# The low halves of the mixer's first weight block, made on GpSimd instead of VectorE

## The chip, the cores and the metric

The kernel runs on one core of one Trainium2 chip. The metric is the time of one execution on the device, in microseconds (us); smaller is better. The core has five engines that matter here: TensorE (PE in the profile; its weight loads are PEld), VectorE (DVE), ScalarE (ACT), GpSimd (POOL) and SyncE (SP), which issues nearly all DMA transfers. They run on their own instruction streams and meet through semaphores.

## What is computed

The reference is a small network of two blocks on 256 tokens of width 2048, in float32:

```python
def reference(x, ...):
    x = first_block(x, ...)      # pool mixer, MLP, dilated attention, MLP; a LayerNorm after each
    return second_block(x, ...)  # SSM and latent attention side by side, then a convolved FFN

# the passage that matters here: the end of first_block, the start of second_block
x = layer_norm(ALPHA * x + sqrelu_mlp(x, mlp_w_up[1], mlp_w_down[1]), ln_mlp_g[1], ln_mlp_b[1])
hn = _rmsnorm(x, attn_norm_w)
proj = hn @ w_in                 # 2048 -> 1856; u, c_q, c_kv, k_pe are cut from it
```

`layer_norm` takes mean and variance over the 2048 features of a token, `_rmsnorm` the mean square over them. `w_in` is the mixer's first matrix; its first 512 columns are the first weight block of the mixer.

## The kernel before

**Precision.** Every float32 matmul is made of three faster ones: a weight w is split into a high half whi (w rounded to the type fp32r) and a low half wlo = w - whi, the activations likewise into xhi and xlo, and the products whi\*xhi, whi\*xlo and wlo\*xhi are added in PSUM. So each weight that comes from memory costs two passes outside TensorE: ScalarE copies `raw` to `whi` (`hi1`, L614, the instruction is L618), and VectorE subtracts (`lo1`, L1241, the instruction is L1244).

**Weights.** They come in chunks of 128 partitions x 2048 columns (1 MB) through four slots s = 0 to 3 of `raw`, `whi` and `wlo`; four chunks are a quad, and quads are counted through the whole program by `QUAD` (the mixer's first is `QUAD["mixer"]`). Three semaphores that only count upwards keep the order: `hi_ready` (one up per high half), `lo_ready` (one up per low half) and `chunk_used` (one up when TensorE is done with a chunk). SP loads a slot again when the low half of the chunk before it is done (`load`, L491: the wait is on `lo_ready`); ScalarE makes the high half when the load has landed and TensorE is done with the slot's last chunk; TensorE starts on a chunk's low half when `lo_ready` has reached its count (`chunk`, L2238). As `lo_ready` is one count for all slots, low halves are made in the order of the chunks.

**The passage from the second MLP to the mixer.** Each engine's order is written out by hand. `resid` holds the running activations by token: two halves tt = 0, 1 of 128 tokens (on the partitions), each of four blocks nb of 512 features. `y_x`, `xhi` and `xlo` hold them turned, with the features on the partitions, in four pieces p of 512 features for each tt. The steps are:

- VectorE adds the MLP's last sums from PSUM to `resid` (`add_half`, L1288) and takes statistics (L1297, closed by L1310), applies the LayerNorm with `gain_block` (L1765, instruction L1767) and `bias_block` (L1770, instruction L1772), four blocks each for tt = 0 and then for tt = 1. Each block is one `scalar_tensor_tensor` over 128x512 whose two inputs, `resid` and a row of gains or biases, lie in SBUF.
- ScalarE squares and sums the rows once the four bias blocks of a tt are done (`row_squares`, L960, instruction L963), and takes the root (L968). For tt = 0 it also makes `xn`, the normalised rows (L976), after VectorE's reciprocal (L1792); for tt = 1 VectorE does (`normalise`, L1324, instruction L1330).
- TensorE turns `xn` by transposes (`turn_x`, L2406, instruction L2413); ScalarE scales a turned piece and makes its high half (`x_piece`, L656, instructions L667 and L672); VectorE makes its low half (`x_low`, L1335, instruction L1339).
- TensorE's `rows_mixed` (L2307, called at L2725) is the mixer's first product, in 512 columns. For tt = 0 it takes the pieces p = 0 to 3 with the weights' high halves (L2319 with xhi, L2322 with xlo), with the transposes of tt = 1 between p = 2 and p = 3; then, per slot, the low half for tt = 0 (L2328), the high half for tt = 1 and the low half of the slot before for tt = 1.

In ScalarE's order the four high halves of the mixer's first quad stand between these steps: slots 0 and 1 before `row_squares(0)`, slot 2 after `x_piece` 1 of tt = 0, slot 3 after the root for tt = 1. In VectorE's order (L1774 to L1817) the low halves stand thus: `lo1(q, 0)` (L1806) behind the last bias block of tt = 1 and ahead of `x_low` of piece 2, `lo1(q, 1)` (L1811) behind `x_low` of piece 3, `lo1(q, 2)` (L1813) and `lo1(q, 3)` (L1815) behind the next two `x_low`. After them VectorE goes on with the low halves of the mixer's second quad (`lo_mixer(4, 8)`, L1905).

**GpSimd.** It has the windowed sums of the pool mixer at the start (L2118, additions of 128x1024), then tables for the SSM, whose last step raises `powers_ready` (L2197). After that it waits for ScalarE's copies of the SSM's drive (`state_copied`, L2202) and does a quarter of the scan; later some sums of squares.

Of the kernel before, what the change touches and what calls it, by code (L numbers as in the profile page):

```python
# [13 lines left out]
F32 = mybir.dt.float32  # L14
F32R = mybir.dt.float32r
I32 = mybir.dt.int32
ALU = mybir.AluOpType
# [10 lines left out]
SLOTS = 4  # L28
CW = 2048
# [22 lines left out]
QUAD, N_QUADS = {}, 0  # L52
# [117 lines left out]
def build(nc, x_t, x_rows, gain_rows, weights, ssm_compact, ssm_skip, features, consts, dist_table, ssm_lam, positions, out):  # L170
    with ExitStack() as ctx:
        def sem(name):
            return ctx.enter_context(nc.semaphore(name))

        def sb(name, shape, dt=F32, scope=ctx):
            return scope.enter_context(nc.sbuf_tensor(name, shape, dt))
# [30 lines left out]
        raw = sb("raw", [P, SLOTS, CW])  # L207
        whi = sb("whi", [P, SLOTS, CW], F32R)
        wlo = sb("wlo", [P, SLOTS, CW], F32R)
# [126 lines left out]
        hi_ready, lo_ready, chunk_used = sem("hi_ready"), sem("lo_ready"), sem("chunk_used")  # L336
        x_landed = [sem(f"x_landed{i}") for i in range(4)]
        piece_landed = [sem(f"piece_landed{i}") for i in range(4)]
        quarter_used = sem("quarter_used")
        piece_hi, piece_lo, next_landed = sem("piece_hi"), sem("piece_lo"), [sem(f"next_landed{i}") for i in range(3)]  # L340
        const_landed, feat_landed, dist_landed, lam_landed, out_landed = sem("const_landed"), sem("feat_landed"), sem("dist_landed"), sem("lam_landed"), sem("out_landed")
        ones_ready = sem("ones_ready")
# [51 lines left out]
        def fill_bank(kind, nb):  # L394

            n = FILL[kind, nb]
            return 0 if n == 5 else 2 if n >= 6 and n % 2 == 0 else 6
# [5 lines left out]
        def row_block(a, tt, nb):  # L403

            return a[:, tt, 512 * nb:512 * nb + 512]
# [73 lines left out]
        def copy_y(op, hf, n, rest, low=None):  # L479


            a, k = n // 4, n % 4
            banks, tiles = (slice(4, 6), slice(0, 4)) if hf == 0 else (slice(6, 7), slice(4, 6)) if (rest if low is None else low) else (slice(7, 8), slice(6, 8))
            src = ps[32 * k:32 * k + 32, banks, :].rearrange("p n (c a x) -> p (n c) a x", c=2, a=4)[:, :, a].rearrange(
                "p c (j b) -> p c j b", j=ROUND)
            dst = y_mix[32 * a:32 * a + 32, tiles, :].rearrange("p c (b j k) -> p c k j b", j=ROUND, k=STEP)[:, :, k]
            return op(dst, src, *rest)
# [750 lines left out]
        def _(dve):  # L1238
            step = Steps(dve, dve_steps)

            def lo1(q, s, width=CW):  # L1241

                dve.wait_ge(hi_ready, q * SLOTS + (s + 1))
                dve.tensor_tensor(wlo[:, s, 0:width], raw[:, s, 0:width], whi[:, s, 0:width].bitcast(F32),  # L1244
                                  ALU.subtract).then_inc(lo_ready, 1)
# [89 lines left out]
            def x_low(name, y, tt, p):  # L1335

                dve.wait_ge(norm_hi, LO0[name] + 4 * tt + p + 1)
                o = slice(4 * p, 4 * p + 4), slice(tt * P, tt * P + P)
                dve.tensor_tensor(xlo[:, o[0], o[1]], y[:, p], xhi[:, o[0], o[1]].bitcast(F32), ALU.subtract).then_inc(norm_lo, 1)  # L1339
# [43 lines left out]
            def mlp_tail(name):  # L1383
                q = QUAD[name] + 2 * (FF // HID) - 1
                return [(nb, (4 + nb, 4 + nb), (q, nb), TAIL[name] + nb + 1) for nb in range(4)]
# [133 lines left out]
            for p in range(1, 4):  # L1519
                x_low_first(p)  # L1520
                c = slice(512 * p, 512 * p + 512)
# [7 lines left out]
            for p in range(2):  # L1529
                c = slice(512 * p, 512 * p + 512)  # L1530
# [127 lines left out]
            q, u = QUAD["pool_out"], UNITS["pool_out"]  # L1658
# [93 lines left out]
            q, u = QUAD["attn_out"], UNITS["attn_out"]  # L1752
# [17 lines left out]
            def bias_block(tt, nb):  # L1770
                r = row_block(resid, tt, nb)
                dve.scalar_tensor_tensor(out=r, in0=r, scalar=row_rstd[:, tt:tt + 1], in1=row["mlp1_b"][:, 512 * nb:512 * nb + 512],  # L1772
                                         op0=ALU.mult, op1=ALU.add).then_inc(rows_biased, 1)
            q, base = QUAD["mixer"], UNITS["mlp1"] + 120  # L1774
            last = mlp_tail("mlp1")
            dve.wait_ge(rows_landed["mlp1"], 32)
# [8 lines left out]
            for nb in range(4):  # L1785
                bias_block(0, nb)
# [16 lines left out]
            x_low("attn2", y_x, 0, 1)  # L1803
            bias_block(1, 2)
            bias_block(1, 3)
            lo1(q, 0)  # L1806
            x_low("attn2", y_x, 0, 2)
            dve.wait_ge(rows_biased, 8)
            normalise("attn2", 1)
            x_low("attn2", y_x, 0, 3)  # L1810
            lo1(q, 1)  # L1811
            x_low("attn2", y_x, 1, 0)
            lo1(q, 2)  # L1813
            x_low("attn2", y_x, 1, 1)
            lo1(q, 3)  # L1815
            x_low("attn2", y_x, 1, 2)
            x_low("attn2", y_x, 1, 3)  # L1817

            def lo_mixer(i0, i1):
# [116 lines left out]
            for n in range(8, 16):  # L1936
                ins = copy_y(dve.tensor_copy, 1, n, ())
# [37 lines left out]
            for nb in range(2):  # L1975
# [3 lines left out]
                for tt in range(2):  # L1979
                    r = row_block(resid, tt, nb)  # L1980
                    ins = dve.scalar_tensor_tensor(out=r, in0=ps[:, fill_bank("out_mla", nb) + tt, :], scalar=mla_rstd[:, tt:tt + 1], in1=r,
                                                   op0=ALU.mult, op1=ALU.add)
# [95 lines left out]
            q, base = q0 + 3 * n - 1, UNITS["ffn"] + 8 * (n - 1)  # L2078
# [24 lines left out]
        def _(pool):  # L2103
# [88 lines left out]
            for n in range(2, 4):  # L2192
# [2 lines left out]
                step(pool.tensor_scalar(hop[:, n, 2, :], hop[:, n, 1, :], -1.0, None, ALU.mult))  # L2195
                step.settle()
            pool.sem_inc(powers_ready, 1)  # L2197

            rest = 16 - SCAN_DVE
            for hf in range(2):  # L2200
# [17 lines left out]
            for h in range(N_HEADS):  # L2218
# [4 lines left out]
                if h:  # L2223
                    ins = pool.tensor_tensor(mla_sum[:], mla_sum[:], mla_square[:], ALU.add)
# [847 lines left out]
```

## Time and profile before

| | us |
|---|---|
| median of 3 runs | 3159.53 (3159.43 to 3160.76) |
| the profiled execution, its own time | 3161.17 |
| its span, first to last instruction | 3159.3 |
| TensorE busy | 3134.1 (99% of the span) |
| VectorE busy | 2028.3 (64%) |
| ScalarE busy | 1839.1 (58%) |
| GpSimd busy | 439.8 (14%) |
| mean granted TensorE clock | 0.998 of full speed |

How to read it: the span is 1.9 us shorter than the time of the same execution. The timeline is counted from the span's start. The views used below are the chain of waits (the work that ended last, followed back from the end, each piece with its start, its share and what it was), the timelines of single engines (start, duration, engine, line of the kernel, operation, output and inputs, shape; in square brackets the idle time just before and what ended it), and windows (the busy time of each engine in a stretch, with the granted clock). In a timeline instructions of one kind in a row are merged (x4), and their duration is that of all of them. An instruction's duration holds the time that it stands for a resource after its semaphores have let it go.

### The profile page before, as it was taken

The numbers are of one execution on the slowest core, as the hardware profiler recorded it, in microseconds if no ns is written. First come the engines' busy times: TensorE is split into PE (matmuls) and PEld (weight loads), VectorE is DVE, ScalarE is ACT, GpSimd is POOL, SyncE is SP. The second block draws the span as 40 slices with busy tenths as digits, with TensorE's granted clock in tenths as the row PEclk, the third lists the DMA queues.
The fourth block names the chain that finished last, engine by engine and source line by source line (L and its number), as shares of the span: only waits on it lengthen the run. The fifth ranks groups of instructions, "written<-read, shape, count | busy, mean of one in ns | idle before, by whom it ended". The sixth has DMA issues, their size and how long they took to land.

```text
span 3159.3 us, 42185 instructions
## 1 busy us (share of the span) xinstructions
PE 3134.1 (99%) x15746; PEld 2685.5 (85%) x15746; DVE 2028.3 (64%) x1839; ACT 1839.1 (58%) x2427; POOL 439.8 (14%) x562
## 2 busy tenths in 40 slices
PE   9999999999999999999999999999999999999998
PEld 9988888888889999988888888879988888888887
DVE  6776665555665554657555656577866766666767
ACT  5457667666773433446555455555654866666655
POOL 2112443344451000000000000004230000000000
PEclk9999999999999999999999999999999999999999
DMA  8556665566555544446555555536345545545453
GB/s 312 187 198 214 218 208 201 207 213 211 207 181 181 201 155 167 180 171 266 190 189 192 199 191 194 193 139 245 142 149 189 215 172 220 189 174 209 182 205 118
DMA packets 119673, 614.19 MB, mean 194 GB/s; under 512 B 13472, under 2 KB 42272, under 8 KB 53152
## 3 DMA queue, kind: packets, MB, share of 16 engines
q1 hardware_dynamic: 97280, 598.77, 52.2%
q10 hardware_dynamic: 22304, 14.16, 1.5%
q8 instruction: 64, 1.05, 0.1%
q14 instruction: 25, 0.20, 0.0%
HBM read 600.30 MB, written 12.58 MB: 194 GB/s over the span
## 4 chain that ended last, share of the span: by engine, by line
PE 95%; DVE 2%; ACT 1%; DMA 1%; issue 0%; SPq 0%; ACTq 0%; DVEq 0%
PE ps L2388 24%; PE ps L2390 23%; PE ps L2389 23%; PE ps L2259 6%; PE ps L2266 3%; PE ps L2242 2%; PE ps L2243 2%; PE ps L2244 2%; PE ps L2573 1%; PE ps L2574 1%; PE ps L2572 1%; PE ps L2287 1%; PE ps L2293 1%; DMA raw<-weights 1%; DVE wlo L1244 1%; PE ps L2461 0%
## 5 line engine op out<-in xcount | busy, mean ns | idle before, releaser
L1244 DVE TENSOR_TENSOR wlo<-raw,whi 128x2048 fp32r<-128x2048 f32 (+2 forms) x564 | 1237.6, 2205 | 676.4 <-ACT whi L618 674.0
L618 ACT ACTIVATE whi<-raw 128x2048 fp32r<-128x2048 f32 (+2 forms) x564 | 1025.5, 1832 | 1071.2 <-PE ps L2390 746.0
L2388 PE MATMUL ps<-whi,x_pair 128*128 128x512 f32 x1760 | 684.7, 389 | 0.0
L2389 PE MATMUL ps<-wlo,x_pair 128*128 128x512 f32 x1760 | 684.7, 389 | 0.0
L2390 PE MATMUL ps<-whi,x_pair 128*128 128x512 f32 x1760 | 684.6, 389 | 0.0
L2388 PE MATMUL ps<-whi,hid_hi 128*128 128x512 f32 x1280 | 499.3, 390 | 0.0
L2389 PE MATMUL ps<-wlo,hid_hi 128*128 128x512 f32 x1280 | 498.0, 389 | 0.0
L2390 PE MATMUL ps<-whi,hid_lo 128*128 128x512 f32 x1280 | 498.0, 389 | 0.0
L2390 PEld LDWEIGHTS ps<-whi,x_pair 128*128 128x128 f32 x1760 | 330.4, 188 | 68.6
L2389 PEld LDWEIGHTS ps<-wlo,x_pair 128*128 128x128 f32 x1760 | 330.4, 188 | 68.5
L2388 PEld LDWEIGHTS ps<-whi,x_pair 128*128 128x128 f32 x1760 | 330.4, 188 | 68.4
L2390 PEld LDWEIGHTS ps<-whi,hid_lo 128*128 128x128 f32 x1280 | 240.3, 188 | 49.9
L2388 PEld LDWEIGHTS ps<-whi,hid_hi 128*128 128x128 f32 x1280 | 240.4, 188 | 49.8 <-issue 0.4
L2389 PEld LDWEIGHTS ps<-wlo,hid_hi 128*128 128x128 f32 x1280 | 240.4, 188 | 49.3
L1282 DVE TENSOR_TENSOR resid<-resid,ps 128x1024 f32<-128x1024 f32 x165 | 200.8, 1217 | 101.2 <-PE ps L2390 100.8
L690 ACT ACTIVATE hid<-up_turns 32x256 f32<-32x256 f32 x512 | 212.9, 416 | 6.1 <-DVE up_turns L1419 0.5
L2259 PE MATMUL ps<-x_pair,whi 128*128 128x512 f32 x768 | 184.5, 392 | 0.0
L420 POOL TENSOR_TENSOR scan_room<-state,hop 128x64 f32<-128x64 f32 (+3 forms) x20 | 10.0, 499 | 1216.1 <-ACT state L1019 1214.5
L2259 PEld LDWEIGHTS ps<-x_pair,whi 128*128 128x128 f32 x768 | 141.4, 188 | 27.5
L2001 DVE SCALAR_TENSOR_TENSOR conv<-up_sum,feat,conv 128x255 f32<-128x255 f32 (+1 forms) x176 | 73.3, 480 | 86.9 <-ACT conv L1187 82.8
L1718 DVE TENSOR_REDUCE qk_t<-ps 128x256 f32<-128x512 f32 x48 | 33.2, 692 | 127.2 <-PE ps L2266 127.2
L2242 PE MATMUL ps<-x_pair,whi 128*128 128x256 f32 x368 | 104.5, 284 | 0.8 <-DVE wlo L1537 0.8
(404 smaller groups left out, 3994.0 us busy)
## 6 DMA issues: line engine op xcount, KB each, us to landing
raw<-weights SPq DMA_DIRECT2D x513, 1024.0 KB, 4.8
raw<-weights SPq DMA_DIRECT2D x32, 768.0 KB, 4.2
read_tab<-read_tables SPq DMA_DIRECT2D x2, 3072.0 KB, 10.7
raw<-weights SPq DMA_DIRECT2D x8, 640.0 KB, 7.9
read_tables<-c_wide ACTq DMA_DIRECT2D x32, 128.0 KB, 1.9
drive_tables<-drive_out ACTq DMA_DIRECT2D x16, 256.0 KB, 3.6
drive_tab<-drive_tables SPq DMA_DIRECT2D x4, 1024.0 KB, 8.7
x_in<-x_t SPq DMA_DIRECT2D x4, 512.0 KB, 9.1
```

Of the source, the lines that this page charges most:

```text
L618: act.activation(whi[:, s, 0:width], raw[:, s, 0:width], ACT.Copy).then_inc(hi_ready, 1)
L690: ins = act.activation(to, src, func)
L1244: dve.tensor_tensor(wlo[:, s, 0:width], raw[:, s, 0:width], whi[:, s, 0:width].bitcast(F32), ALU.subtract).then_inc(lo_ready, 1)
L1282: return dve.tensor_tensor(r, r, ps[:, bank:bank + 2, :], ALU.add).then_inc(sem_, n)
L2001: ins = dve.scalar_tensor_tensor(out=o, in0=up_sum[:, half_, nt, 0:T - lag], scalar=fcol("ffn_conv_w_2", i + tap * (2 * FF2 // P)), in1=o, ...
L2242: pe.matmul(o, w_hi, x_hi, start=first, stop=False)
L2243: pe.matmul(o, w_hi, x_lo, start=False, stop=False)
L2259: ins = pe.matmul(o, whi[:, s, c], x_pair[:, k].rearrange("p h t -> p (h t)"), start=k == 0, stop=False)
L2266: ins = pe.matmul(o[:, 0:T], wlo[:, s, c], xhi[:, k, :], start=False, stop=k == DT - 1)
L2388: pe.matmul(o, xh[:, k, t], whi[:, s, c], start=first and j == 0, stop=False)
L2389: pe.matmul(o, xh[:, k, t], wlo[:, s, c], start=False, stop=False)
L2390: ins = pe.matmul(o, xl[:, k, t], whi[:, s, c], start=False, stop=last and j == 3)
```

## The change

The four `lo1(q, s)` of the mixer's first quad leave VectorE's order. GpSimd makes these low halves in two pieces of 1024 columns each, behind its tables and ahead of its share of the scan, each slot when its high half is ready. It raises a semaphore of its own, `mixer_lo`, once per slot. VectorE waits for that count and raises `lo_ready` in its place (`lo_other`), at four places in its order: slots 0 and 1 behind `x_low` of piece 3, slot 2 behind the second `x_low` of tt = 1, slot 3 behind the third.

```diff
@@ -336,7 +336,7 @@
-        quarter_used = sem("quarter_used")
+        quarter_used, mixer_lo = sem("quarter_used"), sem("mixer_lo")
@@ -1771,6 +1771,10 @@
+            def lo_other(s):
+
+                dve.wait_ge(mixer_lo, s + 1)
+                dve.sem_inc(lo_ready, 1)
             q, base = QUAD["mixer"], UNITS["mlp1"] + 120
@@ -1803,17 +1807,17 @@
             x_low("attn2", y_x, 0, 1)
             bias_block(1, 2)
             bias_block(1, 3)
-            lo1(q, 0)
             x_low("attn2", y_x, 0, 2)
             dve.wait_ge(rows_biased, 8)
             normalise("attn2", 1)
             x_low("attn2", y_x, 0, 3)
-            lo1(q, 1)
+            lo_other(0)
+            lo_other(1)
             x_low("attn2", y_x, 1, 0)
-            lo1(q, 2)
             x_low("attn2", y_x, 1, 1)
-            lo1(q, 3)
+            lo_other(2)
             x_low("attn2", y_x, 1, 2)
+            lo_other(3)
             x_low("attn2", y_x, 1, 3)
@@ -2195,6 +2199,12 @@
             pool.sem_inc(powers_ready, 1)
+
+            for s in range(SLOTS):
+                pool.wait_ge(hi_ready, QUAD["mixer"] * SLOTS + s + 1)
+                for c in (slice(0, 1024), slice(1024, CW)):
+                    ins = pool.tensor_tensor(wlo[:, s, c], raw[:, s, c], whi[:, s, c].bitcast(F32), ALU.subtract)
+                ins.then_inc(mixer_lo, 1)
 
             rest = 16 - SCAN_DVE
```

## Rows read from the trace of the kernel before

**Rows 1.** The page, part 4: shares of the span in the chain, by engine.
```profile
PE 95%; DVE 2%; ACT 1%; DMA 1%; issue 0%; SPq 0%; ACTq 0%; DVEq 0%
```

**Rows 2.** The chain of waits in order of time, 2106 to 2135 us: start, us, what.
```profile
2110.99 2.74 DVE resid L1772 x4
...
2126.25 2.02 ACT xn L963 x2
...
2132.13 1.21 PE ps L2319 x4
```

**Rows 3.** The timeline of VectorE, 2119 to 2141 us: start, us, instruction.
```profile
2122.68 0.16 DVE L1321 RECIPROCAL row_rstd<-row_std 128x1 f32<-128x1 f32 x1
...
2126.13 2.29 DVE L1244 TENSOR_TENSOR wlo<-raw,whi 128x2048 fp32r<-128x2048 f32 x1
2128.33 0.69 DVE L1339 TENSOR_TENSOR x_pair<-y_x,x_pair 128x512 fp32r<-128x512 f32 x1
```

**Rows 4.** The timeline of ScalarE, 2109 to 2143 us: the high halves.
```profile
2109.17 1.92 ACT L618 ACTIVATE whi<-raw 128x2048 fp32r<-128x2048 f32 x1 [0.74 <-PE ps L2390]
2111.89 1.92 ACT L618 ACTIVATE whi<-raw 128x2048 fp32r<-128x2048 f32 x1 [0.80 <-PE ps L2390]
2113.76 1.92 ACT L963 ACTIVATE xn<-resid 128x2048 f32<-128x2048 f32 x1
...
2122.51 1.90 ACT L618 ACTIVATE whi<-raw 128x2048 fp32r<-128x2048 f32 x1
...
2128.49 1.90 ACT L618 ACTIVATE whi<-raw 128x2048 fp32r<-128x2048 f32 x1
...
2140.74 1.92 ACT L618 ACTIVATE whi<-raw 128x2048 fp32r<-128x2048 f32 x1 [1.87 <-PE ps L2328]
```

**Rows 5.** The timeline of TensorE, 2116 to 2135 us.
```profile
2117.25 2.50 PE L2413 MATMUL ps<-const,xn 128*128 128x128 f32 x16
...
2129.07 1.20 PE L2322 MATMUL ps<-whi,x_pair 128*128 128x512 f32 x4 [1.73 <-DVE x_pair L1339]
```

**Rows 6.** The timeline of GpSimd, 37 to 46 us: additions of 128x1024.
```profile
39.33 1.91 POOL L2118 TENSOR_TENSOR win_a<-win_b 128x1024 f32<-128x1024 f32 x1
41.31 4.33 POOL L2118 TENSOR_TENSOR win_b<-win_a 128x1024 f32<-128x1024 f32 x1
```

**Rows 7.** The page, part 5: the scan's first line on GpSimd; idle before it, releaser.
```profile
L420 POOL TENSOR_TENSOR scan_room<-state,hop 128x64 f32<-128x64 f32 (+3 forms) x20 | 10.0, 499 | 1216.1 <-ACT state L1019 1214.5
```

**Rows 8.** The timeline of VectorE, 37 to 46 us.
```profile
40.10 3.28 DVE L1244 TENSOR_TENSOR wlo<-raw,whi 128x2048 fp32r<-128x2048 f32 x1 [4.57 <-ACT whi L618]
```

**Rows 9.** The timeline of GpSimd, 2332 to 2343 us: sums of squares.
```profile
2334.61 2.65 POOL L2224 TENSOR_TENSOR mla_sum<-mla_sum,mla_square 128x256 f32<-128x256 f32 x1
2337.34 2.54 POOL L2221 TENSOR_TENSOR mla_square<-mla_out 128x256 f32<-128x256 f32 x1
```

**Rows 10.** The timeline of VectorE, 2332 to 2343 us.
```profile
2334.21 5.21 DVE L1244 TENSOR_TENSOR wlo<-raw,whi 128x2048 fp32r<-128x2048 f32 x2 [0.84 <-ACT whi L618]
2339.34 1.69 DVE L1880 SCALAR_TENSOR_TENSOR ssm_lo<-y_mix,feat,ssm_hi 128x256 fp32r<-128x256 f32 x2
```

**Rows 11.** DMA issues, 2090 to 2200 us: count, size, median us to landing.
```profile
raw<-weights SPq DMA_DIRECT2D x15, 1024.0 KB, 7.4
```

**Rows 12.** The timeline of GpSimd, 933 to 941 us: tables of the SSM.
```profile
933.20 7.21 POOL L473 TENSOR_TENSOR pow_re<-pow_re,hop 128x32 f32<-128x32 f32 x1
```

**Rows 13.** The timeline of VectorE, 933 to 941 us: low halves of 1536 columns.
```profile
933.96 5.10 DVE L1244 TENSOR_TENSOR wlo<-raw,whi 128x1536 fp32r<-128x1536 f32 x3
```

**Rows 14.** The timeline of TensorE, 2337 to 2342 us.
```profile
2341.18 0.77 PE L2388 MATMUL ps<-whi,ssm_hi 128*128 128x512 f32 x1 [3.04 <-DVE ssm_lo L1880]
```

**Rows 15.** Windows: stretch, length, busy us of each engine, granted clock, DMA.
```profile
2338.00:2342.00 4.00, 0.96 (x4) 0.76 (x3) 3.97 (x6) 0.39 (x1) 3.76 (x4) 0.74 0.88 356
2342.00:2346.00 4.00, 4.00 (x10) 3.04 (x10) 1.84 (x6) 2.79 (x5) 3.61 (x6) 0.50 0.37 156
2346.00:2350.00 4.00, 4.00 (x19) 3.28 (x18) 1.60 (x1) 0.13 (x1) 2.81 (x2) 0.91 0.30 86
```

## The prediction

> **What bounds the kernel now.** I read the chain of waits first. 95% of it is TensorE [rows 1], so a change counts only where TensorE stands still. The change touches one such place: the passage from the second MLP to the mixer, 2106 to 2135 us. There the chain leaves TensorE and runs through VectorE: two groups of blocks of the LayerNorm (gain, then bias, L1767 and L1772) for the first 128 tokens, the same for the other 128 until 2126.2 us, then ScalarE's squares of the rows, and TensorE again at 2132.1 us [rows 2]. The reader is to see that between 2110.99 and 2126.25 us no instruction on that chain is a low half: it is all LayerNorm.
>
> The timeline of VectorE has the four low halves that go [rows 3]. The first runs at 2126.13 us, after the last bias block, for 2.29 us; three more of that length follow, each behind one of the next x_low. The timeline of ScalarE says when each high half is done, and so when GpSimd may begin: 2111.1, 2113.8, 2124.4 and 2130.4 us (start plus length) [rows 4]. The timeline of TensorE has transposes at 2117.25 us straight behind the last MLP matmuls, and a wait of 1.73 us at 2129.07 us [rows 5].
>
> **What goes.** 4 x 2.29 = 9.2 us of VectorE. I cost it at no gain. The first low half does delay x_low of piece 2 (2128.33 instead of 2126.2 us), for which TensorE waits those 1.73 us. But what is late next is the high half of the next piece: it is on ScalarE's chain from 2126.25 to 2132.1 us [rows 2], which starts from the last bias block, not from the low half. TensorE would only wait later, at the transposes and at 2132.1 us. From there it runs without a stop, and the other three low halves were in time. Bounds: 0 to 0.3 us gained (the reciprocal after x_low could start 0.3 us earlier).
>
> **What comes: eight GpSimd pieces.** A GpSimd tensor_tensor of 128x1024 f32 takes 1.90 us when nothing is in its way [rows 6]. Eight take 15.2 us of an engine that otherwise stands here: behind the new instructions is queued the scan, which waits 1214.5 us for ScalarE's copies in the mixer [rows 7]. So its own length is covered. What is not covered is VectorE: the rows show that the two don't read from SBUF side by side. VectorE's low half issued at 40.10 us took 3.28 instead of 2.29 us [rows 8]: it stood for 0.99 us, until 0.15 us before the end of the GpSimd piece at 39.33 us; and the piece of 41.31 us then took 4.33 us behind it [rows 6]. So a VectorE instruction with two inputs in SBUF that is caught behind a whole piece loses 1.90 - 0.15 = 1.75 us. At 2334 us the two take turns: two low halves take 5.21 us together, and two short instructions of 256 columns 1.69 us, with one GpSimd instruction let in at each boundary [rows 9, 10]. The bias and gain blocks and x_low have both inputs in SBUF, too; the additions from PSUM have one.
>
> Step by step with turns taken:
> - The first piece of slot 0 asks at 2111.2 us, while the first bias block runs. It gets in behind that block and holds up the second (1.75 us); the second piece holds up the third block, and the first piece of slot 1 the fourth. 3 x 1.75 = 5.25 us. The second piece of slot 1 runs under the additions from PSUM and costs nothing there; if these collide as well, 1.75 us more.
> - This is on the path: ScalarE's squares wait for the four bias blocks, the transposes at 2117.25 us for those squares. TensorE, out of MLP work at 2117 us, stands until 2117.25 + 5.25 = 2122.5 us.
> - Slot 2's high half is ready at 2124.4 + 5.25 us, in the same place as before relative to VectorE: during x_low of piece 1. Its two pieces hold up the last two bias blocks: 2 x 1.75 = 3.5 us, in the chain to 2132.1 us.
> - Slot 3's pieces meet the normalisation and x_low of piece 3, each of which has about 0.3 us less to wait for than before; I take 0, between 0 and 1.75 us.
> - VectorE's four waits with the counts: the first two stand behind x_low of piece 3, when slots 0 to 2 are long done; behind them are the x_low of the second half, with over 1 us to spare. 0 us.
> - SP's load of slot 0's next block goes with the count, from 2128.4 us to behind x_low of piece 3, some 4.5 us later relative to the rest. It lands in about 7.4 us [rows 11] and is wanted at 2140.74 us [rows 4]: 2133 + 7.4 = 2140.4, just covered. If not, under 2 us. The other loads move by less, the drive tables by nothing.
>
> **Sum**: 5.25 + 3.5 = 8.75 us, bounds 0 (no collision) and 6 x 1.75 = 10.5 us, before the clock. After 2132 us TensorE is the chain, so nothing gives this back.
>
> The Trainium skill, page "SBUF — State Buffer", section "Who interferes with whom", calls the port pair that VectorE and GpSimd share an exclusive lock, held for a whole instruction and won by whoever issues first. By that rule every piece that asks while a block runs goes next, and the sum is the one above; the row of 933.20 us below disagrees and gives 1.75 us. The page "GPSIMD Engine Reference" of the Trainium skill, section "Performance versus the Vector engine", gives 4497 ns for 2048 columns; an estimate from it is 2.25 us a piece and a sum of 10.5 us. The row has 1.90, which I use.
>
> **The rivals.**
> - *VectorE keeps the way in* (not slower). At 933.20 us a GpSimd instruction of 32 columns took 7.21 us [rows 12]: three low halves back to back (5.10 us from 933.96 us) went ahead of it [rows 13]. If the bias blocks do the same, GpSimd waits until 2113.7 us, runs three pieces under the additions, and its fourth gets in only at the reciprocal of 2122.68 us [rows 3], for one delay of 1.75 us; slot 2 waits past the last bias block. 3159.5 + 1.75 = 3161.3 us, no measurable change. Against it: the turns at 2334 us, with short instructions like these.
> - *Half and half*: one stretch takes turns, the other doesn't: +3.5 to +5.25 us, 3163.0 to 3164.8 us.
> - *The clock falls as well.* A stand of TensorE of 3.04 us before 2341.18 us [rows 14] was followed by granted clocks of 0.74, 0.50 and 0.91 in the three windows of 4 us around it [rows 15], that is (at twice the missing share) 2.1 + 4 + 0.7 = 6.8 us at 1.2 instead of 2.4 GHz, of which 5.5 us were work: 2.8 us lost. The stand at 2117 us would be 5.25 us and surely does the same, but the work behind it is sparse enough to hide it. A second one follows: x_low of piece 2 comes 3.5 us later for the pieces and 2.2 us earlier for the low half that went, so TensorE waits for it 1.73 + 3.5 - 2.2 = 3.0 us [rows 5], as long as the one that was followed by the lower clock. But four products (1.20 us) and 16 transposes (up to 2.50 us) [rows 5] come between it and the dense work, and at half the clock they may use up those 5.5 us. If the clock is low when the dense work starts, 3168.3 + 2.8 = 3171.1 us.
> - *No collision* (the pieces' reads fit beside the blocks): 3159.4 us. The waits in [rows 8, 10] speak against it.
>
> **How the numbers follow.** The profiled execution took 3161.17 us for a span of 3159.3 us, 1.6 us over the median 3159.53 us of the runs; I add to the median. Turns taken, clock full when it counts: 3159.5 + 8.75 = 3168.3 us, chance 0.40, the forecast. With the clock 3171.1 us, 0.20. VectorE keeps the way 0.22, half and half 0.10, no collision 0.06, something that gains, 0.02. 0.2% is 6.3 us, about what a measurement of this kernel tells from no change; a gain of so much would need all the idle time of TensorE in the passage, some 6 us. So slower 0.60, same 0.38, faster 0.02. The range goes from 3160.8 us, to take in most of the second case, to 3173.0 us, for slot 3 or the additions colliding.
>
> **What would show it.** In the changed profile: eight GpSimd tensor_tensor of 128x1024 between 2111 and 2145 us, several longer than 1.9 us; the four bias blocks of the first half taking some 8 us instead of 2.74; ScalarE's first squares at about 2119 us instead of 2113.76 [rows 4]; TensorE's first transposes at 2122.5 us and its dense work from about 2141 us instead of 2132.1; a granted clock under 1 near 2120 us. I am wrong if GpSimd's first piece waits until 2113.7 us while the bias blocks keep their length, if the pieces run beside unstretched blocks, or if the end of the kernel moves by less than the first dense matmul does.

## The result and the profile after

The changed kernel takes 3171.86 us (median of 6 runs, 3171.43 to 3172.71), the kernel before in the same session 3159.51 us: a ratio of 1.0039, 95% interval [1.0026, 1.0052]. It is slower by 12.4 us, more than the 0.2% that can be told from no change. The forecast of 3168.3 us had the sign and the mechanism; 3.6 us of size are missing from it. The two profiled executions lie nearer together (spans of 3169.0 and 3159.3 us), as the one of before took 1.7 us more than its median; so what follows compares the stage and not the spans.

The page of the changed kernel: its span, the shares of the chain by engine, and the group of the new instructions (busy, mean ns of one, idle before). Lines of the matmuls stand 10 further on in the code than in the rows of before.

```profile
span 3169.0 us, 42193 instructions
...
PE 96%; DVE 2%; ACT 1%; issue 0%; ACTq 0%; DVEq 0%
...
L2206 POOL TENSOR_TENSOR wlo<-raw,whi 128x1024 fp32r<-128x1024 f32 x8 | 21.7, 2740 | 1163.5 <-ACT whi L618 1163.5
```

TensorE is still nearly all of the chain [rows 1]. The eight pieces are there and took 2.74 us each on the average, where an undisturbed addition of the same size took 1.90 [rows 6]; the 2.74 us hold what a piece waits itself. The timeline of VectorE in the changed kernel shows who paid for it:

```profile
2110.26 9.12 DVE L1772 SCALAR_TENSOR_TENSOR resid<-resid,row_rstd,row_mlp_b 128x512 f32<-128x512 f32 x4
2119.30 0.68 DVE L1288 TENSOR_TENSOR resid<-resid,ps 128x512 f32<-128x512 f32 x1
...
2128.52 1.42 DVE L1772 SCALAR_TENSOR_TENSOR resid<-resid,row_rstd,row_mlp_b 128x512 f32<-128x512 f32 x2
...
2130.45 5.63 DVE L1772 SCALAR_TENSOR_TENSOR resid<-resid,row_rstd,row_mlp_b 128x512 f32<-128x512 f32 x2
...
2138.75 1.67 DVE L1330 TENSOR_SCALAR xn<-resid,row_rstd 128x512 f32<-128x512 f32 x4
2141.97 1.26 DVE L1339 TENSOR_TENSOR x_pair<-y_x,x_pair 128x512 fp32r<-128x512 f32 x1 [1.55 <-ACT x_pair L672]
```

The four bias blocks took 2.74 us before [rows 2] and take 9.12 now: 6.38 us more, 2.13 for each of three. The last two take 5.63 us, where the two ahead of them, while GpSimd had nothing to do, take 1.42: 4.21 more, 2.11 each. The addition from PSUM at 2119.30 us keeps its 0.68 us. The timeline of GpSimd has the pieces that stand against them:

```profile
2110.44 11.15 POOL L2206 TENSOR_TENSOR wlo<-raw,whi 128x1024 fp32r<-128x1024 f32 x4 [1150.17 <-ACT whi L618]
2130.12 5.41 POOL L2206 TENSOR_TENSOR wlo<-raw,whi 128x1024 fp32r<-128x1024 f32 x2 [8.53 <-ACT whi L618]
2140.33 5.17 POOL L2206 TENSOR_TENSOR wlo<-raw,whi 128x1024 fp32r<-128x1024 f32 x2 [4.79 <-ACT whi L618]
```

The first piece asks during the first bias block and gets in behind it; three of the first four pieces hold up a block each and the fourth lies under the additions. The next two hold up the last two blocks. ScalarE and then TensorE wait for these blocks. The timeline of ScalarE (squares of the rows, and the first high half of the next weight block), then that of TensorE:

```profile
2119.41 1.91 ACT L963 ACTIVATE xn<-resid 128x2048 f32<-128x2048 f32 x1 [6.33 <-DVE resid L1772]
...
2136.12 1.91 ACT L963 ACTIVATE xn<-resid 128x2048 f32<-128x2048 f32 x1 [4.38 <-DVE resid L1772]
...
2151.54 1.92 ACT L618 ACTIVATE whi<-raw 128x2048 fp32r<-128x2048 f32 x1 [2.81 <-PE ps L2338]
```

```profile
2122.89 3.62 PE L2423 MATMUL ps<-const,xn 128*128 128x128 f32 x16 [6.39 <-ACT xn L976]
...
2136.74 2.08 PE L2332 MATMUL ps<-whi,x_pair 128*128 128x512 f32 x4 [3.76 <-DVE x_pair L1339]
2139.38 3.65 PE L2423 MATMUL ps<-const,xn 128*128 128x128 f32 x16 [0.56 <-DVE xn L1330]
2142.68 1.50 PE L2329 MATMUL ps<-whi,x_pair 128*128 128x512 f32 x4
```

TensorE stands for 6.39 us ahead of the first transposes, where it had no wait [rows 5], and 3.76 us ahead of the low products of piece 2, where it had 1.73 [rows 5]. Its dense work begins at 2142.68 us, where it was 2132.13 [rows 2]. The windows of the changed kernel (stretch, length, busy us of PE, PEld, DVE, ACT and POOL, granted clock, DMA share, GB/s) show the clock fall in and behind both stands, to 0.50, that is 1.2 instead of 2.4 GHz:

```profile
2118.00:2122.00 4.00, 0.00 (x0) 0.00 (x0) 3.93 (x7) 2.30 (x3) 3.60 (x2) 0.69 0.00 0
2122.00:2126.00 4.00, 3.11 (x15) 3.11 (x16) 3.86 (x9) 3.85 (x9) 0.00 (x0) 0.50 0.00 0
...
2134.00:2138.00 4.00, 1.26 (x3) 1.07 (x4) 2.69 (x2) 1.88 (x2) 1.54 (x1) 0.82 0.00 0
2138.00:2142.00 4.00, 3.44 (x15) 2.74 (x15) 1.86 (x6) 3.94 (x10) 1.67 (x1) 0.50 0.02 4
```

**One measure for all runs.** The profiled executions begin the stage some tenths of a us apart, so I compare *the passage*: from the start of the first bias block on VectorE to the start of the last group of products with wlo (x8) on TensorE. Before it is 2110.99 to 2146.83 us, 35.84 us; changed it is 2110.26 to 2157.63 us, 47.37 us. The passage is 11.5 us longer, 10.6 of it the five held blocks. Of the 12.35 us between the medians the passage leaves 0.8 us that I can't place; the interval of the ratio is 8 us wide.

### The profile page after: what moved, and what is told of

It reads as the page before. It is cut to its first block, busy times and chain, and to the rows that moved or that the text cites. A ratio compares the mean times of both kernels' runs of the same rounds, so it can differ in the third digit from the quotient of the medians.

```text
span 3169.0 us, 42193 instructions
## 1 busy us (share of the span) xinstructions
PE 3136.8 (99%) x15746; PEld 2689.0 (85%) x15746; DVE 2032.6 (64%) x1835; ACT 1836.4 (58%) x2427; POOL 461.5 (15%) x570
## 3 DMA queue, kind: packets, MB, share of 16 engines
q8 instruction: 64, 1.05, 0.1%
## 4 chain that ended last, share of the span: by engine, by line
PE 96%; DVE 2%; ACT 1%; issue 0%; ACTq 0%; DVEq 0%
PE ps L2398 23%; PE ps L2400 23%; PE ps L2399 23%; PE ps L2269 6%; PE ps L2276 3%; PE ps L2252 2%; PE ps L2254 2%; PE ps L2253 2%; PE ps L2583 1%; PE ps L2582 1%; PE ps L2584 1%; PE ps L2297 1%; PE ps L2303 1%; DVE wlo L1244 1%; DVE resid L1772 1%; PE ps L2471 0%
## 5 line engine op out<-in xcount | busy, mean ns | idle before, releaser
L1244 DVE TENSOR_TENSOR wlo<-raw,whi 128x2048 fp32r<-128x2048 f32 (+1 forms) x560 | 1228.1, 2203 | 679.5 <-ACT whi L618 677.1
L2206 POOL TENSOR_TENSOR wlo<-raw,whi 128x1024 fp32r<-128x1024 f32 x8 | 21.7, 2740 | 1163.5 <-ACT whi L618 1163.5
```

## The experiments

The theory: VectorE and GpSimd take turns where both read SBUF, and each held VectorE instruction waits out one whole piece. The rivals: the order (the count and SP's load come later), the clock, a fixed price for each turn. One run also asks what the low halves were worth on VectorE. All edits are to the changed kernel unless said otherwise; "before" is the kernel before, run in the same session; it took from 3159.51 to 3160.69 us in them, so a forecast in absolute us is good to about 1 us. The ratio is taken within a session.

| kernel | us, median | before | ratio, 95% interval | passage, us |
|---|---|---|---|---|
| changed | 3171.86 | 3159.51 | 1.0039 [1.0026, 1.0052] | 47.37 |
| pieces only write | 3160.04 | 3160.69 | 0.9997 [0.9988, 1.0007] | 35.76 |
| no low halves | 3159.46 | 3160.69 | 0.9996 [0.9986, 1.0005] | 35.77 |
| pieces of 512 | 3165.96 | 3160.69 | 1.0016 [1.0006, 1.0026] | 41.66 |
| pieces of 2048 | 3175.38 | 3160.69 | 1.0045 [1.0028, 1.0062] | 51.25 |
| pieces that read once | 3165.35 | 3160.54 | 1.0015 [1.0006, 1.0024] | 41.62 |
| pieces behind the blocks | 3171.65 | 3160.54 | 1.0037 [1.0024, 1.0050] | 46.39 |
| slot 0 alone, late | 3159.77 | 3160.54 | 0.9997 [0.9988, 1.0006] | 35.79 |
| slots 0 and 1 alone | 3166.18 | 3160.31 | 1.0019 [1.0010, 1.0028] | 42.16 |
| slots 2 and 3 alone | 3167.47 | 3160.31 | 1.0021 [1.0012, 1.0030] | 42.86 |
| stands filled, first try | 3174.12 | 3160.54 | 1.0043 [1.0030, 1.0057] | 49.22 |
| stands filled | 3171.37 | 3160.31 | 1.0035 [1.0021, 1.0048] | 46.87 |
| slot 0 with an f32 output | 3171.95 | 3159.66 | 1.0038 [1.0024, 1.0052] | 46.87 |

### Pieces that only write

```diff
-                    ins = pool.tensor_tensor(wlo[:, s, c], raw[:, s, c], whi[:, s, c].bitcast(F32), ALU.subtract)
+                    ins = pool.memset(wlo[:, s, c].bitcast(F32), 0.0)
```

> GpSimd's eight pieces fill wlo with zeros instead of subtracting: same tile, same columns, same order, same semaphores, but no operand is read from SBUF (the subtraction of the first block's low halves is left out). Turns on SBUF reads (the theory): VectorE's bias blocks of the stretch from 2110 us go back from 9.12 to about 2.74 us for four, and from 7.05 to about 2.8 for the next four; the clock keeps its dips as before the change; 3159 to 3161 us. Order and counts (rival): the later count and the later load stay, so 3170 to 3172 us. Clock alone (rival): GpSimd is still busy, VectorE's blocks stay long or the wait of the transposes stays 6.4 us; about 3170 us.

The timelines of VectorE and of GpSimd in this kernel:

```profile
2110.68 2.74 DVE L1772 SCALAR_TENSOR_TENSOR resid<-resid,row_rstd,row_mlp_b 128x512 f32<-128x512 f32 x4
```

```profile
2110.83 1.85 POOL L2206 MEMSET wlo<- 128x1024 f32 x2 [1152.58 <-ACT whi L618]
```

GpSimd writes the same columns in the same order, beside the same blocks (2110.83 us lies inside them), and no block is stretched. Count, load and order are those of the changed kernel, and the loss is gone: it is the reading, not the order.

### No low halves at all

```diff
-            for s in range(SLOTS):
-                pool.wait_ge(hi_ready, QUAD["mixer"] * SLOTS + s + 1)
...
-                ins.then_inc(mixer_lo, 1)
...
-                dve.wait_ge(mixer_lo, s + 1)
+                dve.wait_ge(hi_ready, QUAD["mixer"] * SLOTS + s + 1)
```

> GpSimd does nothing in this stage; VectorE passes the count on after the high halves, at the same place in its program as in the changed kernel; the first block's low halves are left out. Turns (the theory): four bias blocks 2.74 us again, 3159.0 to 3160 us, the time of the kernel before, as the four low halves that VectorE no longer takes were not on the path. If those halves had been on the path, removing them shows as 3150 to 3157. Order and counts (rival): 3170 to 3172, since the place of the count in VectorE's program is that of the changed kernel.

The passage is 35.77 us against 35.84: the 9.2 us of VectorE that the change removes were worth 0.07 us. No way of making these halves elsewhere can gain more.

### The length of a piece

```diff
-                for c in (slice(0, 1024), slice(1024, CW)):
+                for c in [slice(k, k + 512) for k in range(0, CW, 512)]:
```

> The same subtraction in sixteen pieces of 512 columns instead of eight of 1024. Turns with a price by length (the theory): a held block waits 1.05 us instead of 2.1; three held in the first stretch give 3.2 us, two or three in the second 2.1 to 3.2, half a us of clock: 3165 to 3167 us. A fixed price per turn (rival): as many blocks held at 2.1 us each, 3171 to 3173. If every gap between two blocks lets a piece in, more blocks meet a piece in the second stretch (four at 1.05), up to 3168.

The other way, one piece of 2048 columns for a slot:

```diff
-                for c in (slice(0, 1024), slice(1024, CW)):
+                for c in (slice(0, CW),):
```

> The same subtraction in four pieces of 2048 columns, one for a slot. Turns with a price by length (the theory): a held block waits about 4.35 us; two meet one in the first stretch (slots 0 and 1, the latter only if its high half is there in time) and one in the second: three are 13 us, plus about 1 us of clock, 3173 us; if only two are met, 8.7 and 1, 3169. A fixed price per turn (rival): three turns of 2.1 us, 3165 to 3166.

The first four bias blocks, in the timeline of VectorE with pieces of 512 and then of 2048 columns:

```profile
2110.61 5.85 DVE L1772 SCALAR_TENSOR_TENSOR resid<-resid,row_rstd,row_mlp_b 128x512 f32<-128x512 f32 x4
...
2127.71 3.46 DVE L1772 SCALAR_TENSOR_TENSOR resid<-resid,row_rstd,row_mlp_b 128x512 f32<-128x512 f32 x2
```

```profile
2110.20 11.35 DVE L1772 SCALAR_TENSOR_TENSOR resid<-resid,row_rstd,row_mlp_b 128x512 f32<-128x512 f32 x4
...
2132.62 5.70 DVE L1772 SCALAR_TENSOR_TENSOR resid<-resid,row_rstd,row_mlp_b 128x512 f32<-128x512 f32 x2
```

Against 2.74 and 1.41 us without a collision, three blocks lose 3.11 us and two lose 2.05 with pieces of 512 (1.04 and 1.02 each); two lose 8.61 us and one 4.29 with pieces of 2048 (4.30 each). With 2.13 for 1024 that is 2.0 to 2.1 ns for each column, and nothing fixed for a turn. The fixed price falls: it gave 3171 to 3173 us for 512 and 3165 to 3166 for 2048, and the order came out the other way round. The number of held bias blocks hardly grows with the number of pieces (three with 2048 columns, five with 1024 and with 512), since one piece is let in at each boundary between VectorE's instructions; so shorter pieces lose less. The run with 2048 is 2.4 us over the 3173 us that I expected (0.7 us when both are counted from their kernel before, 14.7 instead of 14 us): its x_low of piece 3 is held as well (three x_low take 4.65 us at 2144 us), and TensorE waits 1.31 us for it.

### One operand instead of two

```diff
-                    ins = pool.tensor_tensor(wlo[:, s, c], raw[:, s, c], whi[:, s, c].bitcast(F32), ALU.subtract)
+                    ins = pool.tensor_copy(wlo[:, s, c], raw[:, s, c])
```

> GpSimd copies raw to wlo in the same eight pieces instead of subtracting: one operand read from SBUF instead of two, the same output (the subtraction of the first block's low halves is left out). If GpSimd holds VectorE only by its second read: bias blocks 2.74 us, 3159.3 to 3160.5 us. If any read of GpSimd's takes a turn: each held block loses about the length of the copy, which the traces so far don't show (a piece of zeros took 0.93 us); with 0.9 to 1.1 us, three in the first stretch and two in the second give 4.5 to 5.5 us: 3164 to 3165.

VectorE, then GpSimd, in this kernel:

```profile
2110.43 5.08 DVE L1772 SCALAR_TENSOR_TENSOR resid<-resid,row_rstd,row_mlp_b 128x512 f32<-128x512 f32 x4
```

```profile
2110.60 5.82 POOL L2206 CAST wlo<-raw 128x1024 fp32r<-128x1024 f32 x4 [1150.44 <-ACT whi L618]
...
2133.79 2.03 POOL L2206 CAST wlo<-raw 128x1024 fp32r<-128x1024 f32 x2 [4.77 <-ACT whi L618]
```

TensorE's first dense products:

```profile
2136.16 2.06 PE L2329 MATMUL ps<-whi,x_pair 128*128 128x512 f32 x4
2138.01 1.51 PE L2332 MATMUL ps<-whi,x_pair 128*128 128x512 f32 x4
```

A single read of GpSimd's is enough for a turn. Three blocks lose 2.34 us, 0.78 each, less than the 1.0 us that a copy takes when it is hardly disturbed (2.03 for two). I had put 0.9 to 1.1 us for it; the time of 3165.35 us came out just above the bounds all the same, because the clock fell again (0.50 in the window from 2134 us). The five held blocks are 3.9 us of the 5.8 by which the passage grew; the other 1.9 lie where the clock was low, in the second transposes (3.65 us) and in the first dense products (2.06 and 1.51 us, where they took 1.21 and 1.09 before). No run took the clock out of this kernel, so these 1.9 us are read off and not tested.

The Trainium skill, page "SBUF — State Buffer", section "Who interferes with whom", says that a VectorE instruction with two inputs in SBUF collides with a GpSimd instruction that reads SBUF and not with one that only writes. The traces agree on both: 2.74 us beside the zeros, 5.08 beside the copies.

### The same pieces behind the bias blocks

```diff
             for s in range(SLOTS):
                 pool.wait_ge(hi_ready, QUAD["mixer"] * SLOTS + s + 1)
+                if s in (0, 2):
+                    pool.wait_ge(rows_biased, 4 if s == 0 else 8)
```

> All eight pieces stay on GpSimd, but slot 0's wait for the first four bias blocks and slot 2's for all eight. Turns (the theory): the four bias blocks of 2110 us take 2.74 us again (6.4 us back) and the last two 1.41 us (4.2 us back). Slot 0's pieces run under the additions from PSUM at no cost; of slot 1's, one or two meet gain blocks, at 2.1 us each; slots 2 and 3 meet the normalisation, which reads one operand, and x_low of the second half, 0 to 2 us of it on the path. 3161.5 to 3166 us. Rival (what counts is that GpSimd does the work at all, or that the count comes late): no better than 3170.

The forecast for this run failed: 3171.65 us, no better than the changed kernel. Its timeline of VectorE says why, and it isn't the rival's reason:

```profile
2119.23 4.89 DVE L1767 SCALAR_TENSOR_TENSOR resid<-resid,row_mv,row_mlp_g 128x512 f32<-128x512 f32 x2
...
2128.09 1.41 DVE L1772 SCALAR_TENSOR_TENSOR resid<-resid,row_rstd,row_mlp_b 128x512 f32<-128x512 f32 x2
...
2132.16 7.97 DVE L1330 TENSOR_SCALAR xn<-resid,row_rstd 128x512 f32<-128x512 f32 x4
```

The bias blocks are short again, as expected. But two gain blocks lose 3.48 us (4.89 instead of 1.41), and the four instructions of the normalisation take 7.97 us instead of 1.67: three of them lose 2.1 us each. Together 9.8 us, nearly the 10.6 that was saved. The normalisation reads a single operand from SBUF, and I had taken it to be safe. So the number of SBUF operands alone doesn't decide. The additions from PSUM and the statistics, which read one operand from SBUF as well, are not held, and the normalisation is; it is also the quickest of them, 1.67 us for 2048 columns where four bias blocks take 2.74. The section of the Trainium skill named above lists tensor_scalar among the VectorE operations that can enter a faster mode in which they use the shared ports too; the 7.97 us agree with it.

### Slot 0 alone, behind the first bias blocks

```diff
-            for s in range(SLOTS):
+            for s in range(1):
                 pool.wait_ge(hi_ready, QUAD["mixer"] * SLOTS + s + 1)
+                pool.wait_ge(rows_biased, 4)
...
-            lo_other(1)
+            lo1(q, 1)
```

(Slots 2 and 3 go back to VectorE in the same way.)

> GpSimd takes slot 0 alone, in two pieces behind the first four bias blocks; VectorE takes slots 1 to 3 where it took them before. Turns (the theory): both pieces run under the additions from PSUM and the statistics, bias blocks 2.74 and 1.41 us, and the four low halves were off the path, so 3159.3 to 3160.5 us, the time of the kernel before and no better. If the second piece still runs when the first gain block is issued, that block loses up to 2.1 us: 3161.6. Rival (GpSimd beside VectorE costs in any place): 2 x 2.1 us and the clock, 3164 to 3165.

GpSimd, then VectorE, in this kernel:

```profile
2113.26 4.77 POOL L2207 TENSOR_TENSOR wlo<-raw,whi 128x1024 fp32r<-128x1024 f32 x2 [1153.12 <-ACT whi L618]
```

```profile
2113.02 0.68 DVE L1288 TENSOR_TENSOR resid<-resid,ps 128x512 f32<-128x512 f32 x1
...
2118.77 1.42 DVE L1767 SCALAR_TENSOR_TENSOR resid<-resid,row_mv,row_mlp_g 128x512 f32<-128x512 f32 x2
```

Both pieces fit under the additions and statistics, and nothing is lost: the passage is 35.79 us. They show, too, what a subtraction of this size takes when VectorE doesn't hold it up: 4.77 us for two, 2.39 each. Where GpSimd works decides, not that it works. It is the best version with work on GpSimd, and its time can't be told from the kernel before.

### Each half of the change alone

Slots 0 and 1 on GpSimd, 2 and 3 back on VectorE; then the other way round (with the low halves on VectorE where they stood before; in the second kernel VectorE also waits for its own two counts ahead of slot 2's, which cost no idle time):

```diff
-            for s in range(SLOTS):
+            for s in range(2):
```

```diff
-            for s in range(SLOTS):
+            for s in range(2, SLOTS):
```

> Half of the change: GpSimd takes slots 0 and 1, VectorE slots 2 and 3 where it took them before. Turns (the theory): the first four bias blocks take 9.1 us, the next ones 2.8 us; 6.4 us for three turns, 0 to 1 us for the clock: 3166 to 3167 us. Rival (the two stretches hide each other, so that undoing one changes little): 3170 or more; rival (a loss in one place only, the second): 3160.

> The other half: GpSimd takes slots 2 and 3, VectorE slots 0 and 1 where it took them before. Turns (the theory): the first four bias blocks take 2.74 us, the last two 5.6 us; 4.2 us for two turns, 0 to 1.5 us for the clock: 3163.7 to 3165.5 us, and with the other half (over the kernel before) the whole of the change's 12.3 us within 1.5 us. Rival (the second stretch is covered by TensorE's own waits): 3159.5 to 3161.

The first half costs 6.3 us of passage (42.16 against 35.84), as expected: three held blocks, 6.38 us. The second came out at 7.0 us, over the expected 4.2 to 5.7. Its timelines of VectorE and TensorE, and a window of it:

```profile
2124.57 5.63 DVE L1772 SCALAR_TENSOR_TENSOR resid<-resid,row_rstd,row_mlp_b 128x512 f32<-128x512 f32 x2
2130.12 2.28 DVE L1244 TENSOR_TENSOR wlo<-raw,whi 128x2048 fp32r<-128x2048 f32 x1
...
2137.47 4.48 DVE L1244 TENSOR_TENSOR wlo<-raw,whi 128x2048 fp32r<-128x2048 f32 x1
```

```profile
2133.06 2.07 PE L2333 MATMUL ps<-whi,x_pair 128*128 128x512 f32 x4 [5.96 <-DVE x_pair L1339]
2134.93 3.24 PE L2424 MATMUL ps<-const,xn 128*128 128x128 f32 x16
2137.93 1.19 PE L2330 MATMUL ps<-whi,x_pair 128*128 128x512 f32 x4
...
2142.61 1.20 PE L2333 MATMUL ps<-whi,x_pair 128*128 128x512 f32 x4 [0.75 <-DVE x_pair L1339]
```

```profile
2134.00:2138.00 4.00, 4.00 (x20) 3.62 (x18) 2.70 (x4) 3.90 (x12) 3.56 (x2) 0.54 0.56 233
```

The two held blocks cost 4.22 us, as in the changed kernel. The first low half that I left on VectorE still stands between the late blocks and x_low of piece 2, so TensorE waited 5.96 us for it. Behind this stand the clock was low (0.54), and from the low products of piece 2 to the dense work TensorE took 4.87 us (2133.06 to 2137.93) instead of 3.06 (2129.07 to 2132.13): 1.8 us. The last 1.0 us lies in the dense work, where the second low half was held itself (4.48 instead of 2.29 us) and TensorE waited 0.75 us for the x_low behind it. In us of passage the halves don't quite add up (13.3 against 11.5), since the second differs from the change by more than its slots; by the medians they come to 13.0 against 12.35, within the 1.5 us that I had allowed.

### The clock by itself

The first try put 44 small products of ones into TensorE's first stand and 26 into the second:

```diff
+            for _ in range(44):
+                pe.matmul(ps[:, 1, 0:P], ones[:], ones[:], start=True, stop=True)
             turn_x("attn2", xn, 0)
```

> The changed kernel with 44 small products of ones (into a PSUM bank not in use) ahead of the first transposes and 26 ahead of the low products of piece 2, so that TensorE doesn't stand there. Turns with a small share for the clock (the theory): the bias blocks stay at 9.1 and 7.05 us, the granted clock stays near 1 from 2118 to 2142 us, the second 16 transposes take 1.9 instead of 3.65 us and the end moves by 0.5 to 1.2 us: 3170.6 to 3171.4 us. Rival (the clock is the main part of the loss): 3163 to 3168. If the small products don't keep the clock up, no change: 3171.9.

They ran for 9.99 us and pushed the transposes to 2126.5 us; this run missed its forecast and says nothing of the clock's price. With 26 and 15 instead:

```diff
-            for _ in range(44):
+            for _ in range(26):
...
-                        for _ in range(26):
+                        for _ in range(15):
                             pe.matmul(ps[:, 0, 0:P], ones[:], ones[:], start=True, stop=True)
```

> As the kernel with the filled stand, but with products that fit it: that one's took 0.227 us each, not half as long as supposed, ran 3.6 us past the first stand, and so said nothing of the clock's price. Now 26 ahead of the first transposes (5.9 us of a stand of 6.4) and 15 ahead of the low products of piece 2 (3.4 us of 3.8). Small share for the clock (the theory): bias blocks as long as in the changed kernel, granted clock near 1 throughout, second transposes 1.9 instead of 3.65 us, the end earlier by 0.5 to 1.2 us: 3170.6 to 3171.4 us. Clock as main part (rival): 3163 to 3168.

The timeline of TensorE in this kernel, and its windows:

```profile
2139.40 1.94 PE L2426 MATMUL ps<-const,xn 128*128 128x128 f32 x16 [1.43 <-DVE xn L1330]
2142.01 1.20 PE L2329 MATMUL ps<-whi,x_pair 128*128 128x512 f32 x4 [0.67 <-ACT x_pair L672]
2143.32 1.19 PE L2335 MATMUL ps<-whi,x_pair 128*128 128x512 f32 x4
```

```profile
2122.00:2126.00 4.00, 2.82 (x19) 1.80 (x18) 3.86 (x9) 3.83 (x9) 0.00 (x0) 1.00 0.00 0
...
2138.00:2142.00 4.00, 1.94 (x16) 1.73 (x16) 1.85 (x6) 3.94 (x10) 1.66 (x1) 1.00 0.00 0
```

The clock stays at 1.00, the second transposes take 1.94 instead of 3.65 us, and the passage is 0.50 us shorter (46.87 against 47.37). At full clock TensorE waits 0.67 us for ScalarE's x_pair instead. So the clock's price in the changed kernel is about half a us, and no finer figure can be read: the kernel with an f32 output (the next experiment) has both stands unfilled and its clock at 0.50 in the window from 2138 us, and its passage is 46.87 us too, so two executions with the clock down differ by as much as the filled stands gave back. That the clock is the main part of the loss is ruled out. The bias blocks are as long as in the changed kernel (9.12 and 5.63 us), so the collisions don't hang on TensorE.

### The price of a turn

```diff
+                    o = probe[:, c] if s == 0 else wlo[:, s, c]
-                    ins = pool.tensor_tensor(wlo[:, s, c], raw[:, s, c], whi[:, s, c].bitcast(F32), ALU.subtract)
+                    ins = pool.tensor_tensor(o, raw[:, s, c], whi[:, s, c].bitcast(F32), ALU.subtract)
```

(`probe` is a room of 128x2048 f32 that nothing else uses at that time.)

> The changed kernel, but slot 0's two pieces write their result as f32 into a room of their own (slot 0's low halves of the first block are left out); the other six write fp32r as before. The question is why a held block lost 2.13 us where the forecast had 1.75, taken from additions of 128x1024 with an f32 output. If the output's type sets the price: the second and third bias block lose 1.75 us, the fourth 2.13, the first four blocks take 8.4 us instead of 9.12, and the time is 3171.1 us. If not (a subtraction of this length takes 2.13 us whatever it writes): 9.12 us again, 3171.9 us.

VectorE, then GpSimd, in this kernel:

```profile
2110.57 9.12 DVE L1773 SCALAR_TENSOR_TENSOR resid<-resid,row_rstd,row_mlp_b 128x512 f32<-128x512 f32 x4
```

```profile
2110.76 5.64 POOL L2208 TENSOR_TENSOR probe<-raw,whi 128x1024 f32<-128x1024 f32 x2 [1150.19 <-ACT whi L619]
2116.35 5.56 POOL L2208 TENSOR_TENSOR wlo<-raw,whi 128x1024 fp32r<-128x1024 f32 x2
```

9.12 us again: the type of the output isn't it. What the runs do show is the length of a piece that nothing holds up: 2.39 us for the subtraction (slot 0 alone, late), 1.02 for the copy, and 4.54 for the subtraction of 2048 columns, from slot 3 of the kernel with pieces of 2048 columns:

```profile
2142.57 4.54 POOL L2206 TENSOR_TENSOR wlo<-raw,whi 128x2048 fp32r<-128x2048 f32 x1 [5.45 <-ACT whi L618]
```

A held block lost 2.13, 0.78 and 4.30 us: each time the piece's own length less about 0.25 us. So the price was too low because the subtraction is longer than the addition of [rows 6] (1.90 us) before any turn is taken. Why it is longer stays open. The two differ in the operation and in their operands: that addition reads one tile twice, a little shifted, the subtraction two tiles.

## Why the prediction was right, and where it was off

**What goes: nothing gained.** Right. 0 to 0.3 us was forecast; without any low halves the passage is 0.07 us shorter.

**Which instructions are held: right, all five.** Blocks 2 to 4 of the first stretch and the last two of the second, one piece at each boundary, the fourth piece free under the additions. The squares came at 2119.41 us (forecast 2119) and the transposes at 2122.89 (2122.5), but that closeness is luck: the profiled execution reached the stage 0.7 us earlier, and counted from the first bias block the squares came after 9.15 us, where 8.0 was forecast. That reading SBUF is what collides is shown by the zeros and the copy, which write the same columns without a read and with one. One reading of the prediction was too wide: the chain between 2110.99 and 2126.25 us is not all LayerNorm, it has two x_low in it (0.63 and 0.60 us); nothing hung on it.

**The price of a turn: the mis-sized term.** 1.75 us was taken from the additions of [rows 6]; it measured 2.13. Five times 0.37 is 1.9 us of the 3.6 that are missing. The choice that failed was to take a row of the same shape but another operation and other operands: undisturbed, that addition took 1.90 us and the subtraction 2.39. The prediction's upper bound of 10.5 us, made for a sixth turn, was passed by five. The 2.25 us a piece that the prediction worked out as an estimate from the Trainium skill, page "GPSIMD Engine Reference", section "Performance versus the Vector engine", less the same 0.15 us of overlap gives 2.10 us and a sum of 10.5; the trace has 10.6.

**The clock: fell, but cost little.** The rival's place and order were right: two stands, the clock at 0.50 behind each, the second just ahead of the dense work. Its price of 2.8 us was not: about 0.5 us, so that its 3171.1 us comes near the measured time for another reason. It had counted all work at the lower clock as lost; here most of it ran beside ScalarE, which would have been next to wait for. In two other kernels the price read from the rows was higher: 1.8 us with slots 2 and 3 alone, 1.9 with pieces that read once. The forecast itself had 0 for it.

**Slot 3: 0 forecast, up to 1.75.** Its first piece stretched an x_low from 0.69 to 1.26 us, and its second held the next by 1.7 us (2.98 us for two), mostly off the path. That it cost so little was luck: the normalisation ended at 2140.42 us, 0.1 us after the first piece asked, and the pieces behind the blocks show that each of its instructions can lose 2.1 us on the path. The prediction had 1.75 us at most for slot 3. With the clock full, the products behind it begin 1.31 us after the ones ahead (2142.01 to 2143.32), where that was 1.05 before (2132.13 to 2133.18): 0.3 us or so, of the 0.43 by which the passage, at full clock, exceeds the 10.6 us. (With the clock full, the dense work begins 31.74 us after the first bias block, where it was 21.14 before: the 10.6 us of the held blocks and nothing else.)

**Counts and SP's load: nothing, right.** The next block's first high half (2151.54 us) waited for TensorE, not for its load, and comes 11.5 us later than in [rows 4] like everything else (counted from the first bias block).

**The rivals that fell.** In the passage VectorE did not keep the way in, in any run, and no stretch was free, so "half and half" and "no collision" are out. But what happened at 933.20 us [rows 12, 13], where three low halves went ahead of one short GpSimd instruction, is in twelve of the thirteen other traces as well, that of the changed kernel among them. In the kernel whose pieces only write, the same place took turns instead, one GpSimd instruction of some 1.7 us to each low half. The timelines of GpSimd in the changed kernel, then in that one:

```profile
932.54 7.21 POOL L473 TENSOR_TENSOR pow_re<-pow_re,hop 128x32 f32<-128x32 f32 x1
```

```profile
933.82 1.68 POOL L476 TENSOR_TENSOR pow_re<-pow_re,par 128x32 f32<-128x32 f32 x1
```

So the same instructions can go either way, and what decides is open. That the passage takes turns was a bet on its likeness to 2334 us, and it came out right; nothing in the rows made it sure.

The sum as it should have been: 5 x 2.12 = 10.6, slot 3 and the rest 0.4, the clock about 0.5: 11.5 us of passage. The other 0.8 us of the medians are not placed. The time lies in the stated range because of its upper end, which was set for slot 3 or the additions colliding; what filled it was the price of a turn.

## What to carry to other kernels

Before work is moved to GpSimd, list which VectorE instructions will run beside it and whether the chain goes through them: each one that GpSimd's reads can hold may wait out a whole piece, and here five such waits cost 10.6 us for 9.2 us of VectorE that were worth nothing. If the work must go there, put it under VectorE work that reads PSUM or under statistics, or cut it into short pieces, since the loss goes with the length of a piece and not with their number. Price the turn by the length that a piece of the same operation and operands takes undisturbed, and check first, by leaving the work out altogether, what its removal is worth.

## What the runs showed that was not expected

- A VectorE TENSOR_SCALAR with one SBUF operand (normalisation, 128x512) was held by GpSimd's subtraction: 7.97 us for four instead of 1.67. The statistics (0.69 to 0.70 us each) and the additions from PSUM (0.67 to 0.68) kept their length beside GpSimd's pieces in every run.
- GpSimd's subtraction took 4.77 us for two pieces beside VectorE's additions and statistics, which it didn't hold; that is 0.25 us a piece more than its turns of 2.13 us beside the bias blocks.
